# Attention 1 of a two-block float32 model: forget term and mask added as rows by VectorE, stage order made anew

### What is the reference?

```python
def hybrid_mixer(x, w_in, b_f, pool_w, pool_scale, w_out):
    h = x @ w_in                       # u (512), q, k, v (512 each), f_logit (8 heads)
    ...
    pool_out = pool_mixer(u, pool_w, pool_scale)
    attn_out = forgetting_attention(q, k, v, f_logit)
    return jnp.concatenate([pool_out, attn_out], axis=-1) @ w_out

# forgetting_attention: 8 heads of 64, blocks of 128 queries
    cf = jnp.cumsum(log_sigmoid(f_logit), axis=-1)
    s = jnp.einsum('bhqd,bhkd->bhqk', qb, k) * scale
    s = s + cq[..., :, None] - cf[..., None, :]
    s = jnp.where(kpos[None, :] <= qpos[:, None], s, NEG_INF)
    p = jax.nn.softmax(s, axis=-1)
    return jnp.einsum('bhqk,bhkd->bhqd', p, v)

# the second block has four gated feed-forward parts (ffa, ffb, ffc, ffd) of
def swiglu(x, w_in, w_out):
    gate, up = jnp.split(x @ w_in, 2, axis=-1)
    return (jax.nn.silu(gate) * up) @ w_out      # added to the residual with factor 0.5, x is rmsnorm(h)
```

### Which lines change?

The row -cf of all eight heads is spread to all partitions once, by sixteen 8-row products of 256 columns in the middle of the input projection; ScalarE and VectorE evacuate it with the mask added, into two buffers (`bspb` for tile 0, `forget_tile1` for tile 1, which is the space of `vec`, whose first loads are issued later). A score is then its 64-row product alone, and VectorE adds the prepared rows to it. The order of the stage on all engines is new: scores 0 and 1 stand together, the remaining projection units are cut into halves and put between the groups, and scores 3 comes ahead of the pool products. In the pool mixer ScalarE scales while it evacuates, and VectorE reads PSUM for the low part. In the gated parts only the gate half is multiplied by `rb`; the up half's factor is applied per token when the result is added to the residual. Parts of the diff are left out where only names or counts follow.

```diff
@@ -289,11 +289,13 @@
-        def scores_of(g, a=None):
-
-            at = 2 * (min(g, 1) if a is att1 else g % 2)
-            pair = acc[:, at:at + 2, :].rearrange("p b (i n) -> p (b i) n", i=2)
+        def scores_of(g):
+
+            pair = acc[:, 2 * (g % 2):2 * (g % 2) + 2, :].rearrange("p b (i n) -> p (b i) n", i=2)
             return pair[:, :, 0:P * (GROUPS[g][0] + 1)]
+
+        forget = acc[:, :, :].rearrange("p b (i n) -> p (b i) n", i=2)
+        forget_tile1 = vec[:, :, :].rearrange("p r (i n) -> p (r i) n", n=SEQ)
...
@@ -437,14 +439,14 @@
               .then_inc(bands_loaded, 16)
-            for v in range(VRING):
-                load_vec(v, None, 0)
             pq.wait_ge(table_copied, 1)
             pq.dma_start(dr["table"], reg[0:HEADS, TABLE:TABLE + DISTS]).then_inc(table_stored, 16)
             pq.wait_ge(pool.d_ready, 2)
             for t in range(TT):
                 pq.dma_start(h[:, t, :], dr["x"][t * P:(t + 1) * P, :]).then_inc(h_loaded, 16)
+            for v in range(VRING):
+                load_vec(v, att1.bias_ready, 4)
             pq.wait_ge(half_set, 1)
...
@@ -623,7 +625,7 @@
-                    act.wait_ge(stg.scaled, 4 * c + 2 * i + 1)
+                    act.wait_ge(stg.scaled, 2 * c + i + 1)
                     x = unit_buf(c, i)[:, 0:SEQ]
...
@@ -668,20 +670,29 @@
-                if a is att2:
-                    splits.upto(end + 1)
+                if a is att1:
+                    exps(0)
+                    exps(1)
+                    turned(0)
+                    turned(1)
+                    exps(2)
+                    splits.upto(end + RING - 1)
+                    between()
+                    exps(3)
+                    turned(2)
+                    to_xt(0)
+                    splits.upto(end + RING)
+                    turned(3)
+                    to_xt(1)
+                    return
+                splits.upto(end + 1)
                 exps(0)
                 exps(1)
-                splits.upto(end + 1)
-                between()
                 turned(0)
                 turned(1)
                 splits.upto(end + 4)
-                if a is att2:
-                    to_xt(0)
+                to_xt(0)
                 exps(2)
-                if a is att1:
-                    to_xt(0)
                 turned(2)
...
@@ -715,17 +726,21 @@
                     nc.scalar.activation(e, e, ACT.Ln, bias=1.0).then_inc(gates.ln_ready, 1)
-                if n == GATE_UNIT + 4:
+                if n == GATE_UNIT + 3:
                     act.wait_ge(gates.cf_ready, 1)
                     nc.scalar.activation(nc_hi, reg[0:HEADS, NCF:NCF + SEQ], ACT.Copy).then_inc(gates.nc_hi, 1)
+                if n == GATE_UNIT + 4:
+                    act.wait_ge(gates.rows_ready, 1)
+                    nc.scalar.activation(forget_tile1[:, :, 0:P], forget[:, :, 0:P], ACT.Copy)\
+                      .then_inc(gates.rows_copied, 1)
                 splits.upto(u.m + RING)
             def pooled():
-                splits.upto(w_in.end + RING)
-                act.wait_ge(pool.y_scaled, 4)
-                nc.scalar.activation(xt[:, 0, 0:4, :].rearrange("p k n -> p (k n)"), htf[:, 1024:2048],
-                                     ACT.Copy).then_inc(pool.hi_ready, 1)
+                for g in range(4):
+                    act.wait_ge(pool.y_ready, g // 2 + 1)
+                    nc.scalar.activation(xt[:, 0, g, :], mm[:, g // 2, g % 2 * SEQ:(g % 2 + 1) * SEQ], ACT.Copy,
+                                         scale=st[:, PSC + g:PSC + g + 1]).then_inc(pool.hi_ready, 1)
...
@@ -852,7 +867,8 @@
                 acc_done(dve, src, ready, last)
-                nc.vector.scalar_tensor_tensor(half(t, j), acc[:, 2 * t + j, :], factor, half(t, j),
+                nc.vector.scalar_tensor_tensor(half(t, j), acc[:, 2 * t + j, :],
+                                               st[:, RSTD + t:RSTD + t + 1] if factor is None else factor, half(t, j),
                                                ALU.mult, ALU.add).then_inc(n.sum_ready, 1)
...
@@ -909,7 +925,7 @@
-                    for b in range(2):
+                    for b in range(1 if f.gated else 2):
                         x = unit_buf(c, i)[:, b * SEQ:(b + 1) * SEQ]
...
@@ -969,10 +985,9 @@
-                    dve.wait_ge(stg.scaled, 4 * c + 2 * i + 2)
                     dve.wait_ge(stg.gate_ready, 2 * c + i + 1)
                     x = unit_buf(c, i)
-                    nc.vector.tensor_tensor(x[:, 0:SEQ], x[:, 0:SEQ], x[:, SEQ:N], ALU.mult)\
+                    nc.vector.scalar_tensor_tensor(x[:, 0:SEQ], x[:, 0:SEQ], 0.5, x[:, SEQ:N], ALU.mult, ALU.mult)\
                       .then_inc(stg.hid_ready, 1)
...
@@ -1056,21 +1071,20 @@
                     maxima(0)
-                    splits.upto(end + 2)
+                    maxima(1)
                     evacuate(w_in, len(IN_UNITS) - 2, IN_UNITS[-2])
-                    maxima(1)
                     splits.upto(end + 3)
+                    maxima(2)
                     between()
-                    splits.upto(end + 4)
-                    maxima(2)
+                    maxima(3)
                     scaled(0)
                     scaled(1)
-                    splits.upto(end + 5)
+                    splits.upto(end + 4)
                     turned(0)
-                    maxima(3)
+                    scaled(2)
+                    splits.upto(end + RING - 1)
+                    scaled(3)
                     splits.upto(end + RING)
-                    scaled(2)
-                    scaled(3)
                     filler()
...
@@ -1157,9 +1171,9 @@
                 evacuate(w_in, n, u)
-                if n > 0:
+                if n > 0 and n != GATE_UNIT + 2:
                     splits.upto(u.m + RING - 1)
-                if n == GATE_UNIT + 3:
+                if n == GATE_UNIT + 2:
...
@@ -1172,36 +1186,36 @@
                       .then_inc(gates.nc_ready, 1)
+                    splits.upto(u.m + RING - 1)
+                if n == GATE_UNIT + 3:
+                    dve.wait_ge(const_loaded, 32)
+                    dve.wait_ge(gates.rows_copied, 1)
+                    for to, at in ((bspb[:, :, :], 0), (forget_tile1[:, :, P:SEQ], P)):
+                        nc.vector.tensor_tensor(to, forget[:, :, at:at + P], spread(causal[:, :], [[0, HEADS], [1, P]]),
+                                                ALU.add).then_inc(gates.rows_copied, 1)
                 if n == len(IN_UNITS) - 3:
                     dve.wait_ge(table_ready, 1)
                     nc.vector.tensor_copy(reg[0:HEADS, TABLE:TABLE + DISTS], tp[0:HEADS, 1, 0:DISTS])\
                       .then_inc(table_copied, 1)
                     dve.wait_ge(gates.cq_ready, 1)
                     step(nc.vector.tensor_copy(st[:, CQ:CQ + 16], tp[:, 0, 0:16]))
-            dve.wait_ge(const_loaded, 32)
-
-            def mask_diagonal(g, s):
-                keys = P * (GROUPS[g][0] + 1)
-                d = s[:, :, keys - P:keys]
-                step(nc.vector.tensor_tensor(d, d, spread(causal[:, :], [[0, 4], [1, P]]), ALU.add))
+            dve.wait_ge(gates.rows_copied, 3)
+
+            def forget_and_mask(g, s):
+                t, hh = GROUPS[g]
+                rows = (bspb, forget_tile1)[t]
+                step(nc.vector.tensor_tensor(s, s, rows[:, 4 * hh:4 * hh + 4, :], ALU.add))
             def pooled():
                 evacuate(w_in, len(IN_UNITS) - 1, IN_UNITS[-1])
                 for p in range(2):
                     dve.wait_ge(pool.d_ready, p + 1)
                     nc.vector.tensor_copy(htf[:, p * N:(p + 1) * N], mm[:, p, :]).then_inc(pool.d_copied, 1)
-                for p in range(2):
-                    dve.wait_ge(pool.y_ready, p + 1)
-                    for q in range(2):
-                        g = 2 * p + q
-                        nc.vector.tensor_scalar(htf[:, D + g * SEQ:D + (g + 1) * SEQ],
-                                                mm[:, p, q * SEQ:(q + 1) * SEQ],
-                                                st[:, PSC + g:PSC + g + 1], None, ALU.mult)\
-                          .then_inc(pool.y_scaled, 1)
-                dve.wait_ge(pool.hi_ready, 1)
-                nc.vector.tensor_tensor(xt[:, 1, 0:4, :].rearrange("p k n -> p (k n)"), htf[:, D:2 * D],
-                                        xt[:, 0, 0:4, :].rearrange("p k n -> p (k n)"), ALU.subtract)\
-                  .then_inc(pool.xt_ready, 1)
+                for g in range(4):
+                    dve.wait_ge(pool.hi_ready, 2 * (g // 2) + 2)
+                    nc.vector.scalar_tensor_tensor(xt[:, 1, g, :], mm[:, g // 2, g % 2 * SEQ:(g % 2 + 1) * SEQ],
+                                                   st[:, PSC + g:PSC + g + 1], xt[:, 0, g, :],
+                                                   ALU.mult, ALU.subtract).then_inc(pool.xt_ready, 1)
...
@@ -1221,7 +1235,7 @@
             fused(ffa, f_ffa, n1, gated_unit(ffa))
-            norm(n2, ffa, 0.5)
```

(93 more changed lines are left out.)

### Where does the old version spend its time?

The page is one execution under the profiler, slowest core; times in us unless marked ns, Lnnn a source line. Parts: engine busy times, 40 slices in busy tenths (PEclk is TensorE's granted clock), DMA queues, the critical chain, the costliest instruction groups (busy, mean ns, idle before and its releaser), DMA issues.

```text
span 1395.0 us, 18692 instructions
## 1 busy us (share of the span) xinstructions
PE 1376.0 (99%) x7514; PEld 1185.7 (85%) x7514; DVE 966.6 (69%) x1182; ACT 678.7 (49%) x834; POOL 49.0 (4%) x77
## 2 busy tenths in 40 slices
PE   7999999999999999999999999999999999999997
PEld 6879888888888899988888888888888888888886
DVE  6556755678666767868666767666667977776664
ACT  5532444436445454456455465445554444655442
POOL 1001000011000010001000000000000000000000
PEclk9899999999999999999999999999999999999999
DMA  9533654437555454247554445555374555365540
GB/s 332 195 144 122 246 203 184 182 121 268 195 200 183 181 211 163 80 152 256 203 189 182 183 153 207 190 203 198 133 273 166 211 212 197 129 230 200 195 151 31
DMA packets 38596, 259.91 MB, mean 186 GB/s; under 512 B 4440, under 2 KB 4736, under 8 KB 8816
## 3 DMA queue, kind: packets, MB, share of 16 engines
q1 hardware_dynamic: 34704, 244.86, 47.5%
q0 software_dynamic: 3376, 13.34, 2.7%
q10 hardware_dynamic: 432, 0.52, 0.1%
HBM read 257.65 MB, written 2.63 MB: 187 GB/s over the span
## 4 chain that ended last, share of the span: by engine, by line
PE 92%; DVE 3%; ACT 2%; DMA 1%; issue 1%; SPq 0%; POOL 0%; POOLq 0%; DVEq 0%; ACTq 0%
PE tp L1492 14%; PE mm L1492 14%; PE acc L1344 10%; PE acc L1346 10%; PE acc L1345 10%; PE tp L1499 7%; PE mm L1499 7%; PE mm L1344 5%; PE mm L1345 4%; PE mm L1346 4%; DMA raw<-slabs_dram 1%; ACT whi L522 1%; PE acc L1446 1%; PE mm L1721 1%; DVE wlo L794 1%
## 5 line engine op out<-in xcount | busy, mean ns | idle before, releaser
L794 DVE TENSOR_TENSOR wlo<-raw,whi 128x2048 fp32r<-128x2048 f32 x229 | 522.3, 2288 | 52.0 <-ACT whi L522 51.9
L522 ACT ACTIVATE whi<-raw 128x2048 fp32r<-128x2048 f32 x229 | 436.0, 1909 | 35.8 <-DMA raw<-slabs_dram 26.4
L1492 PE MATMUL mm<-xt,whi 128*128 128x512 f32 x896 | 234.7, 393 | 1.1 <-DVE xt L870 1.0
L1492 PE MATMUL tp<-xt,whi 128*128 128x512 f32 x896 | 234.0, 392 | 0.0
L1344 PE MATMUL acc<-whi,ht 128*128 128x512 f32 x576 | 227.1, 394 | 1.6 <-DVE ht L925 1.6
L1346 PE MATMUL acc<-whi,ht 128*128 128x512 f32 x576 | 224.3, 389 | 0.0
L1345 PE MATMUL acc<-wlo,ht 128*128 128x512 f32 x576 | 224.2, 389 | 0.0
L1492 PEld LDWEIGHTS mm<-xt,whi 128*128 128x128 f32 x896 | 160.4, 189 | 29.2 <-DVE xt L870 1.4
L1492 PEld LDWEIGHTS tp<-xt,whi 128*128 128x128 f32 x896 | 160.6, 189 | 27.6
L595 ACT ACTIVATE ht<-hid 128x256 fp32r<-128x256 f32 (+1 forms) x116 | 54.4, 469 | 169.9 <-DVE hid L975 124.1
L1499 PEld LDWEIGHTS tp<-xt,wlo 128*128 128x128 f32 x896 | 123.0, 190 | 9.3
(11 more groups left out here) (198 smaller groups left out, 1565.1 us busy)
## 6 DMA issues: line engine op xcount, KB each, us to landing
raw<-slabs_dram SPq DMA_DIRECT2D x230, 1024.0 KB, 4.9
vec<-vectors_dram POOLq DMA_DIRECT2D x12, 512.0 KB, 5.8
raw<-slabs_dram SPq DMA_DIRECT2D x3, 512.0 KB, 8.2
tables_dram<-table_dram POOLq DMA_DIRECT2D x1, 1536.0 KB, 8.9
h<-x_dram POOLq DMA_DIRECT2D x2, 512.0 KB, 4.2
htf<-tables_dram POOLq DMA_DIRECT2D x1, 1024.0 KB, 7.5
htf<-vectors_dram POOLq DMA_DIRECT2D x1, 1024.0 KB, 8.7
h<-bands_dram POOLq DMA_DIRECT2D x1, 768.0 KB, 7.2
```

Source lines behind the costliest of these rows:

```text
L522: nc.scalar.activation(whi[:, m % RING, :], raw[:, m % RAW, :], ACT.Copy).then_inc(hi_done, 1)
L794: nc.vector.tensor_tensor(wlo[:, m % RING, :], raw[:, m % RAW, :], whi[:, m % RING, :], ALU.subtract).then_inc(lo_done, 1)
L1492: ins = nc.tensor.matmul(halves_of(out), w[0], xt[:, :, k, :], start=k == 0, stop=k == KD - 1)
```

### How fast was the old version?

| what | before |
|---|---|
| median of 3 runs | 1396.71 us (1392.67 to 1396.92) |
| profiled execution, its own time | 1396.76 us |
| span of the profile | 1395.0 us |
| TensorE matmul busy | 1376.0 us, 99% |
| VectorE busy | 966.6 us, 69% |
| ScalarE busy | 678.7 us, 49% |
| TensorE on the chain that ended last | 92% |
| granted TensorE clock, mean of the span | 0.992 |

### What did the forecast say?

TensorE, busy 99% of the span, was taken to set the time. 1396.7 - 3.0 (net products) - 3.4 (clock) + 0.5 (waits less VectorE gain) = 1390.8 us; predicted 1391 us, between 1384.5 and 1397.

### Faster or slower?

Change in run time: -1.1%.

The kernel takes 1380.57 us (median of 5 runs, 1379.62 to 1383.54), against 1396.73 us before in the same comparison. The ratio is 0.9894, with a 95% interval of 0.9882 to 0.9907: about 1.1% faster, or 14.8 us. The spans of the two profiles differ by 1395.0 - 1381.8 = 13.2 us; the profiled execution after is the slowest of its five.

What follows compares the result with a forecast made beforehand.

Steps and rivals of the forecast that it cites:

- TensorE sets the time, and the change pays through fewer TensorE columns, a higher clock or new waits: Whole kernel: TensorE, busy 99% of the span, sets the time; only fewer columns, higher clock or added waits count.
- The two 8-row products hold TensorE for 0.37 us at 128 keys and 0.43 us at 256 keys, 6.4 us for all: Attention 1 scores: removing two 8-row products per head and tile, eight of each duration, saves 6.4 us.
- Sixteen 8-row products of 256 columns add 3.4 us: Mid-projection: the added products cost half of 0.43 us each, 3.4 us, leaving 3.0 us net saved on the path.
- Half of the loss at the low clock comes back, 3.4 us: Behind score products: shorter groups between full projection products win back half of 6.7 us lost, 3.4 us.
- two of three low stretches: Behind runs of score products: TensorE drops to half clock twice, for 6.7 us each, losing 6.7 us in all.
- As it feared: Mid-projection: 8-row products start their own clock drop, no old one goes; 3.4 us lost, with 5 us waits about 1402 us.
- The tighter order costs 1 to 2 us of waits: Attention 1: probabilities and pool output needed sooner, 1 to 2 us; together with VectorE's gated gain, 0.5 us added.
- VectorE's work in the gated parts is worth 1 us at most: Gated parts: VectorE's work falls, but TensorE hardly waits for it there, so at most 1 us is gained.

### Why the direction was right and the size wrong

The main cause of the measured outcome is that TensorE no longer alternates between score products of 64 rows and products of 8 rows in attention 1. With the old order and the old products, but with the 8-row products widened to 64 rows by zeros, the kernel took 1383.75 us, a ratio of 0.9908 to the kernel before: 12.8 of the 14.8 us that the whole change won. Three things go with the alternation. Each head was slowed at full clock, heads on different halves of the rows did not run side by side, and TensorE fell to the 1.2 GHz level behind such stretches. The forecast was 1391 us, between 1384.5 and 1397; the kernel took 1380.57 us.

- **"TensorE sets the time, and the change pays through fewer TensorE columns, a higher clock or new waits": right as a frame, incomplete as a list.** TensorE is busy for 99% of both spans. The list left out the cost of changing between kinds of product, which was the largest item.
- **"The two 8-row products hold TensorE for 0.37 us at 128 keys and 0.43 us at 256 keys, 6.4 us for all": this is the step that failed.** Those were the distances from the start of the 8-row products to the start of the next score, and they were taken to be all that goes. But the 64-row score beside them shrank too. A head went from 0.78 to 0.15 us at 128 keys and from 1.05 to 0.27 to 0.29 us at 256 keys. All scores took 2 x 3.11 + 2 x 4.21 = 14.6 us, at the pace of the groups that ran at full clock, and take 1.20 + 1.07 + 1.17 = 3.4 us: 11.2 us less. With the products only put in another order, two scores of different row halves and then their four short products, 10.6 us were won with no product taken out. The Trainium skill, TensorEngine Tiling (Array Packing), Key Properties, says that a change of tiling mode drains TensorE, and its section Tiling Modes gives 64 rows and 32 rows as different modes. The run with the short products widened to 64 rows agrees: a group of four heads at 128 keys went from 3.11 to 1.54 us. Neither the drain nor the mode of an 8-row product is in a record; what is shown is the time. A part of that time is not the change of rows itself: in the widened run the first head of a group went from 0.78 to 0.50 us, and its second and third head, on rows 0 to 63 and 64 to 127, took 0.51 us together, side by side.
- **"Sixteen 8-row products of 256 columns add 3.4 us": too high.** In a run of their kind they start 0.117 us apart at full clock, so 1.9 us. The price between scores, 0.21 us, held a part of what the change of rows costs.
- **"Half of the loss at the low clock comes back, 3.4 us": right mechanism, too small.** The loss in the first 125 us, summed as 1 - granted clock, was 8.5 us and is 3.4 us: 5.1 us back. The forecast had counted two of three low stretches. As it feared, there is a new low stretch, 6.8 us at 0.50, which begins within the sixteen 8-row products and holds all of the 3.4 us. TensorE had waited 1.1 us just ahead of them, and no run tells this wait from the products. In the profiled runs of the two kernels that kept all products and only sorted or widened them, the clock did not fall in the first 125 us.
- **"The tighter order costs 1 to 2 us of waits": nearly right, in another place.** The one new wait is 1.1 us ahead of the sixteen products, for VectorE's low part of the forget row. The groups wait for nothing.
- **"VectorE's work in the gated parts is worth 1 us at most": the trace agrees.** All after attention 1 became 0.8 us shorter. The gated parts and the new order together, with the old scores, gave a ratio of 0.9995 (0.9977 to 1.0012).

The sum in the spans: -11.2 for the scores, +1.9 for the sixteen products, -5.1 for the clock, +1.1 for the wait ahead of them, +0.8 for longer waits at the kernel's start and -0.8 behind attention 1 give -13.3 us. The spans differ by 13.2 us. That the two meet so closely is in part chance, since the clock's term is read from a single execution of each kernel.

What stays open: no run changed the clock alone, and where it fell is known for one profiled execution of each kernel only. The mean granted clock of single runs supports the split. Among thirteen runs of the kernel before, the span was 1390.3 us at a clock of 0.997, and 1394.7 to 1397.1 us at 0.993. Two runs of the kernel after had spans of 1381.8 and 1380.3 us at 0.996. So at least 8.5 us remain at about the same clock, near the 8.2 us that the scores, the sixteen products and the wait ahead of them make in the sum. Only one run of the kernel before had so high a clock. Why the clock fell behind some groups of alternating products and not behind others is not shown: before, it did not fall behind the group that starts at 77.51 us.

### What carries over to other kernels?

Price a small matmul from the pace of a run of its own kind, not from the gap it leaves in a mixed sequence: where the pace of the neighbours is far above what the same instruction takes elsewhere, the sequence costs and not the product. When products of few rows have to stand beside others, bring them to the same number of rows with zeros, or sort them by kind; here that alone gave 12.8 and 10.6 us, where the whole change won 14.8. When you sort them, put products of different row halves next to each other, since here they ran side by side. Look at the granted clock behind stretches of few-row products too, since the time it costs appears in the full products that follow.

### What did the runs show of the hardware that was not expected?

Widening the short products from 8 to 64 rows made the sequence cheaper: the group of four heads at 128 keys fell from 3.11 to 1.54 us, and the extra rows cost nothing that shows. An 8-row product in a run of its kind started 0.11 us after the last one at 128 columns and 0.117 us at 256, so the columns did not set that pace.

Two score products of different row halves (rows 0 to 63 and 64 to 127), next to each other, took the 0.42 us that one took next to 8-row products. In the kernel after, the score records of 128 columns are 0.075 us apart (16 in 1.20 us), and the 128-row float32 records of the same columns 0.115 us (24 in 2.76 us).

The granted clock fell to 0.50 with TensorE recorded busy throughout, behind alternating products of 64 and 8 rows (at 55, 62.5 and 93 us before). It stayed at full in the profiled runs with the same products sorted in pairs or widened; in one other run of the sorted kernel its mean was 0.996.
